# Transposes issued by ScalarE, weight loads by SyncE, norm products ahead of their powers, and a finer order of the chains

**Profiler page.** How to read it: one execution, slowest core, us unless ns; L and a number is a source line. 1 busy time by engine, 2 the same in 40 slices (tenths; PEclk the granted TensorE clock), 3 DMA queues, 4 the chain that set the end, 5 groups by cost and what they waited for, 6 DMA issues and landing times.

```text
span 5279.6 us, 85664 instructions; the slowest of 8 cores (5255.6 to 5279.6 us)
## 1 busy us (share of the span) xinstructions
PE 4857.5 (92%) x27311; PEld 2513.1 (48%) x27666; DVE 2613.5 (50%) x4529; ACT 1818.6 (34%) x3708; POOL 664.1 (13%) x1412
## 2 busy tenths in 40 slices
PE   3997899899989998999899989898999999989989
PEld 1543354344544454445444544454445445654654
DVE  2663166416651665166516661566156615743652
ACT  2433233323432343234323432343234323432431
POOL 1001100111011101110101010101010101111011
PEclk9998999899999999999999999999999999999999
DMA  7969679674332343243323332533334336343442
GB/s 160 172 145 206 139 160 186 148 181 134 92 98 73 110 97 99 90 137 98 94 86 96 106 92 95 146 87 90 100 98 92 84 104 163 124 113 101 132 120 73
DMA packets 367831, 622.74 MB, mean 118 GB/s; under 512 B 229856, under 2 KB 232448, under 8 KB 366976
## 3 DMA queue, kind: packets, MB, share of 16 engines
q0 software_dynamic: 114624, 418.43, 30.6%
q1 hardware_dynamic: 252480, 198.54, 14.8%
q10 hardware_dynamic: 288, 0.26, 0.0%
HBM read 550.91 MB, written 111.48 MB: 125 GB/s over the span
## 4 chain that ended last, share of the span: by engine, by line
PE 76%; DVE 7%; DMA 7%; issue 4%; ACT 3%; SPq 2%; POOL 1%; DVEq 0%; ACTq 0%; POOLq 0%
PE ps L389 76%; DMA hT<-scr 4%; ACT scr L396 3%; DVE tm L409 2%; DMA x<-xin 1%; DVE scr L409 1%; DVE x L399 1%; DVE scr L399 1%; SPq L146 1%; POOL rs L399 1%; DVE hT L399 1%; DMA sk_o<-ck 1%; SPq L134 1%; DMA y<-tm 1%; DVE tm L399 0%
## 5 line engine op out<-in xcount | busy, mean ns | idle before, releaser
L389 PE MATMUL ps<-hT,wslot 128*128 128x384 bf16 (+2 forms) x15499 | 2963.9, 347 | 286.9 <-DVE hT L399 247.2
L389 PEld LDWEIGHTS ps<-hT,wslot 128*128 128x128 bf16 x15680 | 1530.9, 99 | 1613.1 <-issue 397.9
L396 ACT ACTIVATE scr<-ps 128x512 bf16<-128x512 f32 (+6 forms) x2110 | 1259.0, 604 | 2488.1 <-PE ps L389 2205.7
L389 PE MATMUL ps<-wslot,big 128*128 128x512 bf16 x5322 | 1197.6, 384 | 58.4 <-DVE big L409 52.2
L389 PEld LDWEIGHTS ps<-wslot,big 128*128 128x128 bf16 (+1 forms) x5440 | 529.0, 98 | 720.2 <-issue 113.9
L399 DVE TENSOR_TENSOR big<-scr 128x384 bf16<-128x384 bf16 (+5 forms) x800 | 338.6, 423 | 673.7 <-ACT scr L396 654.3
L134 POOL DMA_DIRECT2D wslot<-wbf x632 | 337.8, 535 | 2640.0 <-PE ps L389 2614.6
L389 PE MATMUL ps<-big,wslot 128*128 128x384 bf16 (+2 forms) x2832 | 588.3, 344 | 45.4 <-ACT scr L396 33.0
L409 DVE SCALAR_TENSOR_TENSOR tm<-scr,rs,gpost 128x512 f32<-128x512 f32 x68 | 51.0, 749 | 730.3 <-POOL rs L399 720.4
L389 PEld LDWEIGHTS ps<-big,wslot 128*128 128x128 bf16 x2880 | 269.5, 98 | 290.1 <-issue 76.1
L399 DVE TENSOR_TENSOR scr<-ps,ropeT 128x384 f32<-128x384 f32 (+2 forms) x400 | 229.6, 593 | 149.1 <-PE ps L389 142.9
(11 more groups left out here) (81 smaller groups left out, 2032.5 us busy)
## 6 DMA issues: line engine op xcount, KB each, us to landing
wslot<-wbf POOLq DMA_DIRECT2D x632, 512.0 KB, 4.9
wslot<-wts POOLq DMA_DIRECT2D x158, 512.0 KB, 11.3
wbf<-wslot SPq DMA_DIRECT2D x158, 512.0 KB, 11.0
x<-xin SPq DMA_DIRECT2D x33, 512.0 KB, 4.6
y<-tm SPq DMA_DIRECT2D x33, 512.0 KB, 5.3
gpost<-norm_post_mix SPq DMA_DIRECT2D x10, 512.0 KB, 4.1
gpost<-norm_post_mlp SPq DMA_DIRECT2D x10, 512.0 KB, 6.6
sk_o<-ck SPq DMA_DIRECT2D x8, 508.0 KB
```

What stands on the lines that cost most here:

```text
L389: return S.op("pe", lambda e: e.matmul(out, lhsT, rhs, start=start, stop=stop, **kw), reads=reads, writes=writes, signal=signal)
L396: return S.op("act", lambda e: e.activation(out=out, in_=in_, func=func, **kw), reads=reads, writes=writes)
```

**Starting point.**

- median of 3 runs: 5275.86 us
- profiled execution: time, span of its slowest core: 5280.63 us, 5279.6 us
- busy in the span: TensorE, VectorE, ScalarE, GpSimd: 4857.5, 2613.5, 1818.6, 664.1 us
- mean granted TensorE clock of that core: 0.971 of full speed
- first matmul starts: 80.2 us after the start
- chain that ended last, by engine: PE 76%, DVE 7%, DMA 7%, issue 4%, ACT 3%, SPq 2%
- weight loads by GpSimd, bf16: 632, of 512 KB, median 4.9 us to landing

**Reference program.**

```python
def hybrid_layer(x, conv_past, pool_past, k_past, v_past, start, sw_buf, lp):
    ...
    h = rmsnorm(x, g_pre_mix)
    proj = h @ w_in                                                # (B, T, D_IN_PROJ)
    hc, bg, cg, up, q, k, v, gc, gp, ga = jnp.split(proj, SPLIT_IDX, axis=-1)
    conv_out, conv_new = short_conv(cg * hc, conv_past, conv_w)
    y_conv = (bg * conv_out) @ w_conv_out
    pooled, pool_new = multiscale_pool(up, pool_past, start)
    y_pool = jnp.einsum('btgc,gcd->btgd', pooled.reshape(B, T, POOL_GROUPS, POOL_GROUP_W),
                        w_pool).reshape(B, T, POOL_W) * pool_scale
    ...
        attn = swa_banded(q, k, v, sinks)      # 128-query blocks on the previous and current key block
    ...
    y_attn = attn @ w_attn_out
    merged = jax.nn.sigmoid(gc) * y_conv + jax.nn.sigmoid(gp) * y_pool + jax.nn.sigmoid(ga) * y_attn
    x = x + rmsnorm(merged @ w_mix_out, g_post_mix)
    f = jnp.square(jax.nn.relu(rmsnorm(x, g_pre_mlp) @ w_up)) @ w_down
    x = x + rmsnorm(f, g_post_mlp)
    return x, conv_new, pool_new, k_new, v_new
```

**Modification.**

- `dma_turn` (every transpose) is issued by ScalarE, no longer by SyncE. The attention unit issues its transpose one step later.
- The bf16 weight loads are issued by SyncE, no longer by GpSimd; stores of cast weights lag by 8 pieces, not 5.
- `chain_mix` multiplies the PSUM rows by `gpost` while the power is computed, gives the banks back, and then does one fused multiply-add into `x`. `chain_down` does the same, and squares and multiplies the first half already when its product ends (`down_half`).
- `tick()` comes twice in a mixing row and in an up-projection piece and more often in the first half of the down-projection; the weight multiplication of `hT` comes two ticks after its transpose, not three.
- All gate units of B stand between the mixing rows of A, none behind them.
- An attention unit does both its score products in one step, then waits three steps.
- At the start, `x` of group B is loaded ahead of the rotary table, and the unused identity is left out.

The diff, without declarations:

```diff
--- before.py
+++ after.py
@@ -140,10 +140,10 @@
         return tok
 
     def dma_turn(self, dsem, out, in_, reads=(), writes=()):
-        self._deps("sp", reads, writes)
+        self._deps("act", reads, writes)
         if dsem.last is not None:
-            self._wait("sp", dsem.last, True)
-        inst = self.eng["sp"].dma_start_transpose(out=out, in_=in_)
+            self._wait("act", dsem.last, True)
+        inst = self.eng["act"].dma_start_transpose(out=out, in_=in_)
         dsem.val += 16
         inst.then_inc(dsem.h, 16)
         tok = (dsem.key, dsem.h, dsem.val, None)
...
@@ -378,8 +378,9 @@
     ropeB = Buf("rope")
     ropesem = [DmaSem(nc, "drope0"), DmaSem(nc, "drope1")]
     TM = SmallRing(nc, "tm", D, 2)
+    tmidle = [0, 1]
     ysem = [DmaSem(nc, f"dy{i}") for i in range(2)]
-    RS = SmallRing(nc, "rs", 4, 48)
+    RS = SmallRing(nc, "rs", 4, 64)
     R16 = SmallRing(nc, "r16", 8, 8)
     scr = Scratch(nc, nscr)
     osem = [DmaSem(nc, f"do{i}") for i in range(4)]
...
@@ -429,7 +427,7 @@
             S.dma("pool", wsem[s], wslot[s][:, :], wts[l, n, :, :], writes=[wB[s]])
             stores.append((s, l, n))
         else:
-            S.dma("pool", wsem[s], wslot[s][:, :], wbf[l, n, :, :], reads=[wbfB[l][n]], writes=[wB[s]])
+            S.dma("sp", wsem2[s], wslot[s][:, :], wbf[l, n, :, :], reads=[wbfB[l][n]], writes=[wB[s]])
 
     stores = []
 
@@ -439,13 +437,14 @@
             S.dma("sp", wstsem[s], wbf[l, n, :, :], wslot[s][:, :], reads=[wB[s]], writes=[wbfB[l][n]])
 
     def pump(lag=3):
-        store_pieces(5 if wstate["n"] < len(pieces) // len(tiles) else 0)
+        store_pieces(8 if wstate["n"] < len(pieces) // len(tiles) else 0)
         while wstate["n"] < len(pieces):
             prev = wstate["n"] - nslot
             if prev >= 0 and (prev not in released or released[prev] + lag > wstate["age"]):
                 break
             issue_piece(wstate["n"])
             wstate["n"] += 1
+            store_pieces(8)
 
     def weight(ti, l, kind, idx):
         i = pidx[(ti, l, kind, idx)]
@@ -501,8 +500,8 @@
         act(htm.h[0:np_, 0:D], x[0:np_, slot, :], AF.Identity, [xB[slot], rB], [htm.b], scale=r[0:np_, :])
         turn(hT[:, :, col:col + np_], htm.h[0:np_, 0:D], [htm.b], [hTS[slot]])
         htm.free()
-        for _ in range(3):
-            yield
+        yield
+        yield
         tt("dve", hT[:, :, col:col + np_], hT[:, :, col:col + np_],
            gT[:, l, :].unsqueeze(2).to_broadcast([128, 8, np_]), ALU.mult, [hTS[slot], gB], [hTS[slot]])
 
@@ -517,39 +516,47 @@
         act(halves(junk.h[0:np_, 0:D]), pap, AF.Square, pbufs, [junk.b, ssB], accum_out=ssT[0:np_, 0:1])
         junk.free()
         r, rB = rstd(ssT, ssB, np_, 4.0)
-        yield
-        tm, tmB = TM.get()
-        stt(halves(tm[0:np_, :]), pap, r[0:np_, :], halves(gpost[0:np_, :]), ALU.mult, ALU.mult,
-            pbufs + [rB, gpostB], [tmB])
+        while not tmidle:
+            yield
+        ix = tmidle.pop(0)
+        tm, tmB = TM.t[:, ix, :], TM.b[ix]
+        tt("dve", halves(tm[0:np_, :]), pap, halves(gpost[0:np_, :]), ALU.mult, pbufs + [gpostB], [tmB])
         banks.put(b0, b0 + 1)
-        tt("dve", x[0:np_, slot, :], x[0:np_, slot, :], tm[0:np_, :], ALU.add, [xB[slot], tmB], [xB[slot]])
+        yield
+        stt(x[0:np_, slot, :], tm[0:np_, :], r[0:np_, :], x[0:np_, slot, :], ALU.mult, ALU.add,
+            [tmB, rB, xB[slot]], [xB[slot]])
+        tmidle.append(ix)
         yield
         yield from chain_norm(slot, np_, gmlpT, kB["gmlp"], l, gi, col)
 
-    def chain_down(ti, l, slot, np_, st, bk, gi, col):
-        srcs = [(st.f[0:np_, 0:512], st.b), (ps[0:np_, bk, :], pB[bk])]
+    def down_half(np_, bk, i, ss, ssB, out, outB):
         junk = scr.get()
-        s2, s2B = RS.get()
-        for i, (ap, b_) in enumerate(srcs):
-            act(junk.h[0:np_, 0:512], ap, AF.Square, [b_], [junk.b, s2B], accum_out=s2[0:np_, i:i + 1])
+        act(junk.h[0:np_, 0:512], ps[0:np_, bk, :], AF.Square, [pB[bk]], [junk.b, ssB], accum_out=ss[0:np_, i:i + 1])
         junk.free()
+        tt("dve", out, ps[0:np_, bk, :], gpost[0:np_, i * 512:(i + 1) * 512], ALU.mult, [pB[bk], gpostB], [outB])
+        banks.put(bk)
+
+    def chain_down(ti, l, slot, np_, st, ss, ssB, bk, gi, col):
+        while not tmidle:
+            yield
+        ix = tmidle.pop(0)
+        tm, tmB = TM.t[:, ix, :], TM.b[ix]
+        down_half(np_, bk, 1, ss, ssB, tm[0:np_, 512:1024], tmB)
         sa, saB = RS.get()
-        tt("pool", sa[0:np_, 0:1], s2[0:np_, 0:1], s2[0:np_, 1:2], ALU.add, [s2B], [saB])
+        tt("pool", sa[0:np_, 0:1], ss[0:np_, 0:1], ss[0:np_, 1:2], ALU.add, [ssB], [saB])
         r, rB = rstd(sa, saB, np_, 1.0)
         yield
-        ix = TM.i
-        tm, tmB = TM.get()
-        for i, (ap, b_) in enumerate(srcs):
-            stt(tm[0:np_, i * 512:(i + 1) * 512], ap, r[0:np_, :], gpost[0:np_, i * 512:(i + 1) * 512],
-                ALU.mult, ALU.mult, [b_, rB, gpostB], [tmB])
+        dst, dstB = (x[:, slot, :], xB[slot]) if l < L - 1 else (tm, tmB)
+        for i, (src, b_) in enumerate(((st.f[0:np_, 0:512], st.b), (tm[0:np_, 512:1024], tmB))):
+            cs = slice(i * 512, (i + 1) * 512)
+            stt(dst[0:np_, cs], src, r[0:np_, :], x[0:np_, slot, cs], ALU.mult, ALU.add,
+                [b_, rB, xB[slot]], [dstB])
         st.free()
-        banks.put(bk)
         if l < L - 1:
-            tt("dve", x[0:np_, slot, :], x[0:np_, slot, :], tm[0:np_, :], ALU.add, [xB[slot], tmB], [xB[slot]])
+            tmidle.append(ix)
             yield
             yield from chain_norm(slot, np_, gpreT, kB["gpre"], l + 1, gi, col)
             return
-        tt("dve", tm[0:np_, :], x[0:np_, slot, :], tm[0:np_, :], ALU.add, [xB[slot], tmB], [tmB])
         more = [a for a in loads[ti + 1] if a[0] == slot] if ti + 1 < len(tiles) else []
         for args in more:
             load_x(ti + 1, args)
@@ -557,8 +564,9 @@
         r0 = (starts[ti] + slot) * 128
         dst = y[r0:r0 + 128, :] if slot < nb else ys[:, :]
         final_toks.append(S.dma("sp", ysem[ix], dst, tm[0:np_, :], reads=[tmB]))
+        tmidle.append(ix)
         for args in more:
-            for _ in range(4):
+            for _ in range(3):
                 yield
             yield from chain_norm(slot, args[1], gpreT, kB["gpre"], 0, args[2], args[3])
 
@@ -614,14 +622,14 @@
         load_x(0, args)
     S.op("dve", lambda e: e.memset(chalf[:, :], -0.5), writes=[kB["chalf"]])
     S.dma("act", DmaSem(nc, "dkvec"), vec[:, :], c_vec[:, :], writes=[vecB])
-    kstage("act", [(identb[:, :], "identb"), (rotb[:, :], "rot")], c_mat[:, :], 256)
+    kstage("act", [(rotb[:, :], "rot")], c_mat[:, 128:256], 128)
     S._wait("pool", xB[nA0 - 1].w, True)
     wstate["n"] = 1
     pump(0)
     S._wait("sp", wB[3].w, True)
-    load_rope(0)
     for args in loads[0][nA0:]:
         load_x(0, args)
+    load_rope(0)
     S.op("dve", lambda e: e.memset(cstate[:, :, :, :].rearrange("p a b c -> p (a b c)"), 0.0),
          writes=[b for l in range(L) for b in cstB[l]])
     S.op("dve", lambda e: e.memset(pstate[:, :, :, :].rearrange("p a b c -> p (a b c)"), 0.0),
@@ -763,13 +771,16 @@
 
         whs = (["prev"] if has_prev else []) + ["cur"]
         PT = {}
+        pairs = {}
         for which in whs:
             kt, ktB, _, _ = kv_of(which)
-            b0 = banks.pair(apair)
+            b0 = pairs[which] = banks.pair(apair)
             for r in range(2):
                 mm(ps[:, b0 + r, :].rearrange("p (a b) -> p a b", a=4), kt[r * 64:(r + 1) * 64, p, :],
                    V["QT"][r * 64:(r + 1) * 64, 4 * p:4 * p + 4, col:col + 128], True, True,
                    [ktB, QTB[g.gi]], [pB[b0 + r]], signal=True)
+        for which in whs:
+            b0 = pairs[which]
             pt = scr.get()
             ptv = pt.h.rearrange("p (r w) -> p r w", r=2)[:, :, 0:512]
             act(ptv, ps[:, b0:b0 + 2, :], AF.Exp, [pB[b0], pB[b0 + 1]], [pt.b], scale=0.125)
@@ -1117,6 +1130,7 @@
                     wm, wmB = weight(ti, l, "wmix", (cgi, c // 4))
                     mm(ps[0:np_, b0 + cgi, :], V["QT"][:, c, col:col + np_], wm[:, c % 4, :], c == 0, c == 7,
                        [wmB, OTB[g.gi]], [pB[b0 + cgi]], signal=(c == 7))
+                tick()
             chains.append((g.gi, chain_mix(l, slot, np_, b0, g.gi, col)))
 
         for i in range(8):
@@ -1138,14 +1152,12 @@
         gp_some(2)
         for ri, r in enumerate(rowsA):
             mix_row(r, (0, 2))
-            tick()
             if ri < len(rowsA) - 1:
-                gp_some(max(1, (len(todo) - 3) // (len(rowsA) - 1 - ri)))
-        gp_some(8)
+                gp_some(-(-len(todo) // (len(rowsA) - 1 - ri)))
+        assert not todo
         done(ti, l, "wpool", 0)
         for r in rowsB:
             mix_row(r, (0, 2, 4))
-            tick()
         for cgi in range(2):
             for kh in range(2):
                 done(ti, l, "wmix", (cgi, kh))
```

(37 more changed lines are left out.)

**Estimate beforehand.** TensorE was taken as the bound, busy 4857.5 of 5279.6 us. From 5276 us, minus 100 at the seams, minus 10 at the start, plus 15 for issues in attention, gave about 5180 us, 8 times in 10 between 5085 and 5290.

**Outcome.** Slower: a run takes 2.6% more time than it did.

The changed kernel takes 5425.4 us (median) where the kernel before takes 5289.91 us beside it: a ratio of 1.026, 95% interval 1.0196 to 1.0323. The forecast was 5180 us. Some executions run at a lower granted clock on one die or both and take longer (up to 6058.36 us here): they are in the medians, and the ratios and profiles are of the others.

A forecast was written before the change was run, and what follows sets the result against it.

The forecast's parts named there:

- I charge 1 to 2 us a layer and tile: Attention stretch: two transpose issues raise ScalarE's busy time from 12.58 to about 15 of 22 us; 15 us lost in all.
- 3 to 4 us of idle time less at each of 20 seams: Between mixing and up-projection and between layers: less TensorE idling, half as much again by the clock, about 100 us gained.
- those that the forecast went by: TensorE's waits for normed rows hT: 247 us in 30 places, 80.2 at the start, 167 between mixing, up-projection and layers.
- The fused multiply-add: Chains between mixing and up-projection and between layers: fusing the add into x removes a VectorE step of 1.24 us each.
- The new queues, which were to help at the seams: Between mixing and up-projection and between layers: transposes leave SyncE's queue of loads and stores; within the about 100 us gain.
- the two slow transposes at seams (9.03 and 15.84 us): Between mixing and up-projection or layers: slow from standing behind SyncE's loads and stores, against a median landing of 3.2 us.
- The start: Kernel start, 80.2 us to the first matmul: may give back 10 us.
- The strongest other side: Seams: weight bursts slow transposes, ScalarE held up to 21.45 us, PSUM waits; about 5380 us; slower by over 2%: 0.08.

**Why the prediction was wrong.**

**The main cause.** ScalarE issues each attention unit's transpose ahead of the two Exps (the exponentials of the scores) of the unit that starts next, and these Exps wait for the 1.19 us of the issue, which itself waits for the first unit's output on VectorE. The output of the unit between waits for these Exps, and its transpose is the next issue. That makes a loop of 5.39 us a unit where TensorE's output products followed each other at 3.95 to 4.80 us before, and a full tile's attention stretch takes 78.6 us, not 67.0. With only these 132 transposes issued by SyncE the stretch is 66.9 us and the kernel took 5298.9 us, a ratio to the kernel before of 1.004 where the whole change has 1.026; with the issue left on ScalarE but one step later, behind the Exps, the stretch is 66.9 us too, the kernel took 5309.97 us and the ratio is 1.0067. So about 2 per cent of the time, most of the loss, is the place of this instruction.

**The step that failed: "I charge 1 to 2 us a layer and tile" for the issues in attention.** It measured 11.6 us in the stretch of a full tile, and 102.2 us over the first four tiles where 15 were charged for all five. The charge was reached by adding the issues to ScalarE's busy time, 12.58 us of 22, and by counting two of them in 22 us; a full tile has 14 units in its 67 us, so four to five. But the right count would not have mended it: 14 times 1.19 us fit into the idle time of ScalarE, and with the transpose one step later they do fit. What had to be asked was what stands behind the issue in ScalarE's order, and whether that work leads back to the next issue. The Trainium skill says (PSUM — Partial Sum Buffer, Engine vs sequencer instructions) that the queues of ScalarE, VectorE and GpSimd are strictly first in, first out. This trace agrees: the Exps start 0.2 us after the issue ends, 1.5 to 2 us after their first scores are there.

**What the scores have to do with it.** The prediction charged nothing to placing an attention unit's score products side by side. By itself that is right: with transposes on SyncE and weight loads on GpSimd as before, and the scores adjacent, the stretch is 67.0 us. With the issue on ScalarE it is not: 73.4 us with the scores apart, 78.6 with them adjacent. With the scores apart only one Exp stands in the loop at a time; side by side both do. So the issue alone costs 6.4 us a stretch and adjacency 5.2 more, on top of it only.

**The gain at the seams: "3 to 4 us of idle time less at each of 20 seams", about 100 us with the clock.** There is a gain, but the sum was too large and its places were others. With all transposes on SyncE and the weight loads on GpSimd again, the early products, finer ticks and new order of gate units, tried only together, take tiles 1 to 3 from 3209.9 to 3161.8 us, 8 us a pass through a layer against a forecast of about 10. But over the whole kernel this is a ratio of 0.9945, some 29 us; what the first tile gives back, where weights are cast and stored, was not taken apart. The waits that shrank are not those that the forecast went by: in these three tiles TensorE waits 94.4 us for the normed rows `hT` where it waited 87.0, in 8 places and no longer 18, while its waits for ScalarE's scratch fall from 29.1 to 5.7 us and those for the gated sums (`big`) from 31.6 to 18.2. The fused multiply-add did not take a step of VectorE out of the chain either: behind the square the changed kernel still has two, of 1.22 and 1.28 us, and what left the chain is the power on GpSimd (0.19 and 0.55 us), which now runs beside the first of them.

The new queues, which were to help at the seams, take part of the gain away: of those 48 us the changed kernel keeps 21 outside attention. Mixing is 73.1 us with the norms' transposes on ScalarE and 67.7 without; it stays at 72.9 with attention's transposes moved and at 72.3 with the weight loads moved. So by elimination it goes with the norms' transposes on ScalarE, which no run moved alone. In the changed kernel's trace the chain of this stretch goes from such an issue (1.23 us at 2653.66) over the next row's square on ScalarE, VectorE and a gate to TensorE at 2658.82, so the same kind of cause is likely, but it was not tested. In return the second half of the down-projection is shorter with the new queues (312.2 and 337.0 us in the six passes of these tiles); with the weight loads alone back on GpSimd it takes 331.4, so this part goes with the weight loads on SyncE.

**Transposes behind SyncE's loads.** The prediction took the two slow transposes at seams (9.03 and 15.84 us) for a matter of SyncE's queue. On ScalarE, away from the loads and stores, transposes land in a median of 3.1 us where it was 3.2, and two at seams still take 7.59 and 8.93; what holds these up was not tested. The Trainium skill says (DMA: Bandwidth & Descriptors, Issuing engines are not separate DMA queues) that DMAs started by ScalarE, SyncE or GpSimd run on the same 16 DMA engines and interleave, so that several issuers save only the time to issue. The landing times here agree; the issue itself takes 1.23 us on ScalarE and 1.26 on SyncE.

**The start.** Forecast 10 us earlier; the first matmul starts at 83.1 us, not 80.2. With transposes and weight loads on their old engines and all else changed it starts at 76.1 us, so some 4 us of gain were there and the new queues took more than that back.

**The strongest other side.** The prediction's own way to a slower kernel had ScalarE held up by the transposes it issues, and PSUM waiting for it, 5 us at each of 20 seams, about 5380 us. The kind of wait was right, and mixing is indeed 5.4 us longer with the norms' transposes on ScalarE than without. But most of the loss is in attention, which it did not name, by the median issue and not by the rare long ones.

**What to carry to other kernels.**

Before a DMA issue moves to an engine that computes, write down what stands right behind it in that engine's order, and follow that work round: if it leads back to the next issue, the issue's time is added to every turn, however idle the engine is by its busy share. Put the issue behind the work that others wait for: one step later brought the attention stretch here from 78.6 back to 66.9 us. A change of many parts is best tested with its queues and its order apart, since a part that costs nothing by itself, as the adjacent scores, can add to the loop that another part makes.

**What was unexpected of the hardware.**

An issue on ScalarE delays what stands behind it and not what stands ahead: in the kernel with the transpose one step later, the 1.21 us of the issue begin at 2429.62, while an Exp of 1.02 us from 2429.20 still runs, and lie beside the next Exp at 2430.11, which is ahead of it in the program. So there the issue takes none of the engine's time. And 632 weight loads of 512 KB on SyncE and not on GpSimd, with all else as in the changed kernel, mean a busy time of GpSimd of 316.1 and not 654.8 us, but no difference in the kernel's time that its runs can tell: a ratio of 1.026 (1.0196 to 1.0323) and not 1.0292 (1.0176 to 1.0407).
